# A two-layer encoder with expert retrieval: which engine adds the first tile's expert rows, where its projections stand, and latents squared tile by tile

## The chip, the cores and the metric

The kernel runs on one core of a Trainium2 chip. A core has five engines, each with its own instruction queue, which run beside one another and wait for one another by semaphores: TensorE (PE in the profile), VectorE (DVE), ScalarE (ACT), GpSimd (POOL) and SyncE (SP). The metric is the device time of one execution in microseconds; the median of three runs is given.

## The reference, cut to what matters

Two layers work on 512 tokens of 1024 values, in float32. Each layer does

```
h = rms_norm(x, g_mix);  z = h @ w_in                 # columns for four groups of heads
y = concat(rms_norm(attention_g(z)) for 4 groups)     # windowed, axial, dilated, latent (MLA)
x = x + y @ w_out
hf = rms_norm(x, g_ffn)
qry = hf @ w_q                                         # 8 heads, 2 halves of 128
s1, s2 = top-16 of qry_half @ sub_keys (128 keys each)
best, eidx = top-16 of the 256 sums, 16 experts a head
gate = softmax(best)
x = x + sum over 8 heads * 16 experts of gate * gelu(u[eidx] . hf) * v[eidx]
```

and a last RMS norm follows. Each token so needs 128 rows of a table with 16384 experts, in which u and v of an expert stand side by side (2 x 1024 floats, 8 KB). In the latent group the latents `c_q` (256 wide) and `c_kv` (128 wide) are RMS-normalised before they are used.

## The kernel before

The 512 tokens are four tiles of 128, one token a partition. A layer has two parts.

**Projections and attention.** TensorE works through 64 units, `u` (16 heads of 4 query tiles). For each, VectorE finds the maximum of the scores (`maxima`), ScalarE the exponentials (`probs`), TensorE turns them (`turn`), VectorE or ScalarE copies the result out of PSUM, and TensorE multiplies by the values (`product`). Other small work stands between units on VectorE, in the dictionary `between`: there the latents' squares (`c_squares`, L1100), their sums, the variance, the inverse of the root (which ScalarE takes in `root(l, ROOT_C, ...)`) and the norms, ahead of unit 13, in which the latents are needed. GpSimd rotates the keys and queries of two groups; its last operations (L442 to L447) run while the first units do.

**Expert rows.** A "row" `n` is one of 512 slots: tile `n // 128`, slot `s = n % 128`. For each row:

- GpSimd issues one indirect DMA (L460) that brings, for all 128 tokens of the tile, the expert in that slot, 8 KB each, into a buffer of a ring. The ring has six buffers while tile 0 is worked on and eight later. A buffer is used again once the row in it is worked off, in order.
- VectorE takes the dot product of u with the normalised tokens ("the dot", L1477).
- ScalarE takes its Gelu (L975), multiplies by the gate, which gives the weight (L979, semaphore `w_done`), and makes a diagonal matrix of it (L985).
- TensorE multiplies the diagonal by v and adds up in PSUM (L765). Rows for which `on_dve(n)` holds go another way: VectorE adds weight times v to the tokens (`add_row`, L1390), `DVE_LAG` rows behind the dot, and no diagonal is made.

While the rows of tile 0 run, work of the part before is left over and stands between them, in the functions `after_row` (TensorE, ScalarE) and `before_row` (VectorE), which go by the slot `s`:

- In steps 1 to 31, at odd `s`, TensorE does a quarter of an output projection of tiles 2 and 3 (`out_part`, L635, the names `("out", 4)` to `("out", 7)`); VectorE adds it to the tokens in `residual`, which frees its PSUM bank.
- `norm_turned("hT2", t)` turns the normalised tile `t` in two halves, each in a PSUM bank (L485); ScalarE copies them in `norm_out`. The normalising itself is a sum of squares on ScalarE (`squares`), a variance on VectorE, a root on ScalarE (with its own function table) and a multiplication on VectorE (`second_norm`).
- From `QRY_AT` on, each slot has two of the eight matmuls of a second projection (`queries_part`, L682) for tiles 1 to 3, 16 lists in 64 slots; ScalarE copies each out (`query_out`, L776). SyncE loads the weights of later lists into the room that comes free (12 loads), and behind the last it loads the first quarter of the next layer's `w_in`.
- VectorE searches tile 0's and tile 1's lists in small steps (`route`).

From `("out", 4)` on, these results share two PSUM banks in turn, in the order of `OUT_STEPS`; `begin` makes TensorE wait until the result before in the same bank is copied out. Each queue is worked off in the order written: a wait holds all that stands behind it on that engine.

Before the rows of tile 0 begin, the queries of that tile are projected and turned in five lists, which ScalarE copies out (`first_queries_out`, `first_queries_turned_out`); with the first lists alone the experts of rows 0 to 31 can be found, so the gathers of rows 0 to 5 start before the last lists are done.

Of the kernel before, what the change touches and what calls it, by code (L numbers as in the profile page):

```python
# [28 lines left out]
NT = SEQ // P  # L29
# [29 lines left out]
QRY_AT = 43  # L59
# [16 lines left out]
def on_dve(n):  # L76

    return n < 4
# [6 lines left out]
DVE_LAG = 3  # L85
# [16 lines left out]
             ("out", 3), ("q0", 2), ("q0", 3), ("q0T", 2), ("q0", 4), ("q0T", 3), ("q0T", 4), ("out", 4), ("hT2", 2),  # L102
             ("hT2", 3), ("out", 5), ("out", 6), ("hT2", 4), ("hT2", 5), ("out", 7), ("hT2", 6), ("hT2", 7)]
# [102 lines left out]
def trunk(nc, x, w_in, w_out, w_q, w_uq, w_ukv, subk, peer_uv, g_mix, g_ffn, g_group, g_final, g_c, g_qk,  # L206
          sink, rope, rope_m, masks, out):
    with ExitStack() as ctx:
# [258 lines left out]
        def _(pe):  # L467
            pe.wait_ge(ident_done, 1)
            for l in range(DEPTH):
# [225 lines left out]
                def after_row(t, s):  # L695

                    if t == 0:
# [3 lines left out]
                        elif s == 8:  # L701
                            norm_turned("hT2", 1, NT + 2)
                        elif s == 24:
                            norm_turned("hT2", 2, NT + 3)
                        elif s == 40:
                            norm_turned("hT2", 3, NT + 4)
# [66 lines left out]
        def _(act):  # L773
# [13 lines left out]
            for l in range(DEPTH):  # L787
# [86 lines left out]
                for u in range(UNITS):  # L874
# [4 lines left out]
                    if u == 6:  # L879
                        root(l, ROOT_C, 8, LATENTS)  # L880
# [32 lines left out]

                def after_row(t, s):

                    if t == 0:
                        if s == 0:
                            root(l, ROOT_2 + 1, 1, 1)
                        elif s == 9:
                            norm_out("hT2", 1)  # L920
                        elif s == 19:
                            freed(act, l, ("out", 5))
                            squares(2)
                        elif s == 20:
# [5 lines left out]
                        elif s == 118:  # L930
# [40 lines left out]
                for t in range(NT):  # L971
                    for s in range(SLOTS):
                        n = t * SLOTS + s
                        act.wait_ge(dot_done, l * ROWS + n + 1)
                        nc.scalar.activation(AGELU[:, s:s + 1], ADOT[:, s:s + 1], ACT.Gelu).then_inc(gelu_done, 1)  # L975
                        if n in ROUTE_OF:
                            act.wait_ge(gate_ready, l * ROUTES + ROUTE_OF[n] + 1)
                        act.wait_ge(gelu_done, l * ROWS + n + 1)
                        nc.scalar.activation(WGT[:, s:s + 1], AGELU[:, s:s + 1], ACT.Copy,  # L979
                                             scale=GATE[t % 2][:, s:s + 1]).then_inc(w_done, 1)  # L980
                        if not on_dve(n):
                            act.wait_ge(w_done, l * ROWS + n + 1)
                            if l * PE_ROWS[-1] + PE_ROWS[n] > NDIAG:
                                act.wait_ge(row_used, l * PE_ROWS[-1] + PE_ROWS[n] - NDIAG)
                            nc.scalar.activation(DIAG[:, PE_ROWS[n] % NDIAG, :], ID[:], ACT.Copy,  # L985
                                                 scale=WGT[:, s:s + 1]).then_inc(diag_ready, 1)
                        after_row(t, s)
# [7 lines left out]
        def _(dve):  # L995
# [41 lines left out]
            for l in range(DEPTH):  # L1037
# [122 lines left out]
                between = {0: c_squares, 2: c_sums_q, 4: c_sums_kv,  # L1160
                           5: lambda: variances([(4, 256), (4, 128)], LATENTS),
# [231 lines left out]
                def before_row(t, s):  # L1393

                    if t == 0:
# [5 lines left out]
                        elif s == 5:  # L1401
                            second_norm(1)
# [149 lines left out]
```

## Time and profile before

| | us |
|---|---|
| median of three runs | 3364.02 |
| the three runs | 3363.42, 3364.02, 3369.94 |
| the profiled execution's own time | 3361.93 |
| its span, first to last instruction | 3360.1 |

| engine | busy us | share |
|---|---|---|
| PE | 2862.6 | 85% |
| DVE | 1966.7 | 59% |
| ACT | 1243.2 | 37% |
| POOL | 1129.3 | 34% |

The trace has one line for each instruction with its start and duration, in microseconds from the start of the span. "Idle before" is how long the engine did nothing ahead of it, and what is named behind the arrow ended that. Durations of matmuls are modelled and overlap, so the distance from start to start is the measure. The DMA share counts the time that packets took, whether they moved or waited; GB/s counts bytes.

### The profile page before, as it was taken

How to read it: one execution, taken by the hardware profiler on the slowest of the kernel's cores; microseconds unless marked ns; L12 is line 12 of the kernel's file. 1: busy time of each engine (PE TensorE's matmuls, PEld its weight loads, DVE VectorE, ACT ScalarE, POOL GpSimd, SP SyncE). 2: the span in 40 equal slices, each digit the busy share in tenths (PEclk: the TensorE clock that was granted, in tenths of full speed). 3: DMA queues.
4: the chain of work that ended last, by engine and by line, in shares of the span. 5: the costliest groups of instructions: out<-in, count | busy, mean ns of one | idle time of the engine just before them, and what ended most of it. 6: DMA issues, size and time to landing. Idle time of an engine off the chain costs nothing.

```text
span 3360.1 us, 28617 instructions
## 1 busy us (share of the span) xinstructions
PE 2862.6 (85%) x7912; PEld 1292.1 (38%) x7912; DVE 1966.7 (59%) x4515; ACT 1243.2 (37%) x3766; POOL 1129.3 (34%) x1047
## 2 busy tenths in 40 slices
PE   8899999978777787777798999999787777777777
PEld 4576445523322332222245764454233223322222
DVE  1564774666855685544415657646778547855444
ACT  1253433333333333433313634433333333334333
POOL 1100443343443354333211003433444333443332
PEclk9999999999999999999999999999999999999999
DMA  4211899999999999999832128999999999999997
GB/s 177 82 51 51 331 401 390 374 421 421 421 422 421 421 418 421 421 422 421 365 114 82 51 90 340 402 389 365 422 421 422 421 421 420 420 420 422 422 421 327
DMA packets 166284, 1146.03 MB, mean 341 GB/s; under 512 B 21360, under 2 KB 21872, under 8 KB 33520
## 3 DMA queue, kind: packets, MB, share of 16 engines
q0 software_dynamic: 147456, 1073.81, 78.0%
q1 hardware_dynamic: 18672, 70.40, 5.5%
q8 instruction: 67, 1.10, 0.1%
q14 instruction: 89, 0.73, 0.1%
HBM read 1142.03 MB, written 2.10 MB: 341 GB/s over the span
## 4 chain that ended last, share of the span: by engine, by line
DMA 42%; PE 40%; DVE 11%; ACT 4%; issue 2%; POOL 1%; DVEq 1%; ACTq 0%; POOLq 0%
DMA WB<-in_peer_uv_dram,SH 19%; PE BK L765 16%; DMA QK<-in_peer_uv_dram,SH 12%; DMA HT<-in_peer_uv_dram,SH 8%; PE BK L501 6%; PE BK L682 5%; DMA SH<-in_peer_uv_dram,SH 3%; PE BK L597 3%; PE BK L576 3%; DVE WB L1477 3%; PE BK L635 2%; PE BK L655 2%; ACT SH L985 1%; PE BK L584 1%; DVE QK L1477 1%
## 5 line engine op out<-in xcount | busy, mean ns | idle before, releaser
L765 PE MATMUL BK<-WB,SH 128*128 128x512 f32 x2192 | 1075.8, 620 | 232.7 <-ACT SH L985 232.1
L1477 DVE CUSTOM_DVE_ANT_0 WB<-WB,H 128x1024 f32<-128x1024 f32 x552 | 673.8, 1224 | 526.1 <-DMA WB<-in_peer_uv_dram,SH 525.9
L460 POOL DMA_INDIRECT WB<-in_peer_uv_dram,SH x552 | 593.3, 1075 | 849.9 <-PE BK L765 815.1
L765 PEld LDWEIGHTS BK<-WB,SH 128*128 128x128 f32 x2192 | 395.4, 193 | 868.9 <-ACT SH L985 530.3
L975 ACT ACTIVATE SH<-SH 128x1 f32<-128x1 f32 x1024 | 206.9, 202 | 1379.3 <-DVE SH L1477 1377.9
L765 PE MATMUL BK<-HT,SH 128*128 128x512 f32 x768 | 377.2, 618 | 106.5 <-ACT SH L985 103.8
L985 ACT ACTIVATE SH<-ID,SH 128x128 f32<-128x128 f32 x1016 | 407.7, 401 | 33.2
L460 POOL DMA_INDIRECT SH<-in_peer_uv_dram,SH x140 | 144.6, 1033 | 623.6 <-DVE SH L1345 395.3
L1477 DVE CUSTOM_DVE_ANT_0 HT<-HT,H 128x1024 f32<-128x1024 f32 x192 | 234.7, 1225 | 181.8 <-DMA HT<-in_peer_uv_dram,SH 181.8
L765 PE MATMUL BK<-SH 128*128 128x512 f32 x552 | 271.8, 615 | 55.3 <-ACT SH L985 55.3
L765 PE MATMUL BK<-QK,SH 128*128 128x512 f32 x552 | 273.9, 619 | 47.3 <-ACT SH L985 47.0
L979 ACT ACTIVATE SH<-SH 128x1 f32<-128x1 f32 x1024 | 301.4, 294 | 34.2
L460 POOL DMA_INDIRECT HT<-in_peer_uv_dram,SH x192 | 196.0, 1021 | 292.9 <-PE BK L765 282.6
L765 PEld LDWEIGHTS BK<-HT,SH 128*128 128x128 f32 x768 | 133.9, 190 | 344.0 <-ACT SH L985 229.4
L1477 DVE CUSTOM_DVE_ANT_0 QK<-QK,H 128x1024 f32<-128x1024 f32 x140 | 171.5, 1225 | 146.5 <-DMA QK<-in_peer_uv_dram,SH 146.4
L1477 DVE CUSTOM_DVE_ANT_0 SH<-SH,H 128x1024 f32<-128x1024 f32 x140 | 171.2, 1223 | 109.9 <-DMA SH<-in_peer_uv_dram,SH 109.9
L460 POOL DMA_INDIRECT QK<-in_peer_uv_dram,SH x140 | 150.2, 1073 | 206.9 <-PE BK L765 196.9
L501 PE MATMUL BK<-WB,HT 128*128 128x488 f32 x512 | 211.0, 573 | 0.0
L682 PE MATMUL BK<-HT,WB 128*128 128x384 f32 x512 | 186.1, 486 | 0.0
L765 PEld LDWEIGHTS BK<-SH 128*128 128x128 f32 x552 | 99.2, 192 | 215.2 <-ACT SH L985 128.5
L765 PEld LDWEIGHTS BK<-QK,SH 128*128 128x128 f32 x552 | 99.3, 193 | 206.6 <-ACT SH L985 124.3
L1005 DVE COPY SH<-BK 128x512 f32<-128x512 f32 (+3 forms) x92 | 59.4, 647 | 181.0 <-PE BK L501 165.9
(151 smaller groups left out, 2424.9 us busy)
## 6 DMA issues: line engine op xcount, KB each, us to landing
WB<-in_w_q_dram SPq DMA_DIRECT2D x56, 512.0 KB, 7.8
WB<-in_w_in_dram SPq DMA_DIRECT2D x8, 1952.0 KB, 9.2
WB<-in_peer_uv_dram,SH POOLq DMA_INDIRECT x552, 15.1
QRY<-in_w_out_dram SPq DMA_DIRECT2D x2, 4096.0 KB, 13.0
QRY<-in_masks_dram SPq DMA_DIRECT2D x4, 1024.0 KB, 16.7
HT<-in_peer_uv_dram,SH POOLq DMA_INDIRECT x192, 15.3
SH<-in_peer_uv_dram,SH POOLq DMA_INDIRECT x140, 14.9
QK<-in_peer_uv_dram,SH POOLq DMA_INDIRECT x140, 15.2
```

The costliest lines, as they stand in the source:

```text
L460: nc.gpsimd.indirect_dma_start(out=RING[RING_AT[n]], out_offset=None, in_=table, in_offset=bass.IndirectOffsetOnAxis(ap=IDX[t % 2][:, s:s ...
L501: ins = nc.tensor.matmul(b[:, 0:ZC], HT[:, k, t * P:(t + 1) * P], WZ[c][:, k, :], start=(k == 0), stop=(k == KD - 1))
L576: nc.tensor.matmul(BK[:, t, ks], QT[0:w, i % 2, t * P:(t + 1) * P], keys[:, ks], start=True, stop=True).then_inc(s_full, 1)
L597: ins = nc.tensor.matmul(OUT[:, t, :], PT[:, u % 3, kt * P:(kt + 1) * P], v, start=(kt == key_tiles(u)[0]), stop=(kt == key_tiles(u)[-1]))
L635: ins = nc.tensor.matmul(b, HT[:, k, t * P:(t + 1) * P], WO[:, k, n * 512:(n + 1) * 512], start=(k == 0), stop=(k == KD - 1))
L655: ins = nc.tensor.matmul(b.rearrange("p (a n) -> p a n", n=P), HT[:, k, 0:P], wq[:, a0 % QB:a0 % QB + a1 - a0, k, :], start=(k == 0), stop ...
L682: ins = nc.tensor.matmul(b[:, 0:SEQ - P], WQ[WQ_FROM + i % QB][:, k, :], HT[:, k, P:SEQ], start=(k == 0), stop=(k == KD - 1))
L765: ins = nc.tensor.matmul(YV[t % 2][:, b, :], DIAG[:, PE_ROWS[n] % NDIAG, :], RING[RING_AT[n]][:, D + b * 512:D + (b + 1) * 512], start=(n ...
L975: nc.scalar.activation(AGELU[:, s:s + 1], ADOT[:, s:s + 1], ACT.Gelu).then_inc(gelu_done, 1)
L979: nc.scalar.activation(WGT[:, s:s + 1], AGELU[:, s:s + 1], ACT.Copy, scale=GATE[t % 2][:, s:s + 1]).then_inc(w_done, 1)
L985: nc.scalar.activation(DIAG[:, PE_ROWS[n] % NDIAG, :], ID[:], ACT.Copy, scale=WGT[:, s:s + 1]).then_inc(diag_ready, 1)
L1477: v.tensor_tensor_reduce(out=u, in0=u, in1=H[:, t, :], scale=1.0, scalar=0.0, op0=ALU.mult, op1=ALU.add, accum_out=ADOT[:, s:s + 1])\
```

## The change

- Rows 0 to 5 instead of 0 to 3 are added by VectorE, and beside them 16 more: every fourth of rows 44 to 107. They no longer go through TensorE. `DVE_LAG` falls from 3 to 2.
- ScalarE handles rows 0 to 3 before the copy of the last first-query list, and rows 4 and 5 before the last turned one.
- The turned tiles of `hT2` stand at steps 16, 32 and 43 instead of 8, 24 and 40, each behind two whole output projections, and the steps on ScalarE and VectorE that belong to them move along. The second projections start at slot 45 instead of 43.
- The latents' squares are four operations, in units 0 to 3, and what follows them stands one or two units later.

The lines in parentheses name the engine and stand for no code.

```diff
-QRY_AT = 43
+QRY_AT = 45
...
 def on_dve(n):
 
-    return n < 4
+    return n < 6 or 44 <= n < 108 and n % 4 == 0
...
-DVE_LAG = 3
+DVE_LAG = 2
...
 OUT_STEPS = [("out", 0), ("out", 1), ("hT2", 0), ("hT2", 1), ("out", 2), ("q0", 0), ("q0T", 0), ("q0", 1), ("q0T", 1),
-             ("out", 3), ("q0", 2), ("q0", 3), ("q0T", 2), ("q0", 4), ("q0T", 3), ("q0T", 4), ("out", 4), ("hT2", 2),
-             ("hT2", 3), ("out", 5), ("out", 6), ("hT2", 4), ("hT2", 5), ("out", 7), ("hT2", 6), ("hT2", 7)]
+             ("out", 3), ("q0", 2), ("q0", 3), ("q0T", 2), ("q0", 4), ("q0T", 3), ("q0T", 4), ("out", 4), ("out", 5),
+             ("hT2", 2), ("hT2", 3), ("out", 6), ("out", 7), ("hT2", 4), ("hT2", 5), ("hT2", 6), ("hT2", 7)]
...
 (TensorE, after_row)
-                        elif s == 8:
+                        elif s == 16:
                             norm_turned("hT2", 1, NT + 2)
-                        elif s == 24:
+                        elif s == 32:
                             norm_turned("hT2", 2, NT + 3)
-                        elif s == 40:
+                        elif s == 43:
                             norm_turned("hT2", 3, NT + 4)
...
 (ScalarE, attention)
-                    if u == 6:
+                    if u == 7:
                         root(l, ROOT_C, 8, LATENTS)
...
 (ScalarE, the body of the old loop over rows becomes row(n))
+                def row(n):
+
+                    t, s = n // SLOTS, n % SLOTS
+                    act.wait_ge(dot_done, l * ROWS + n + 1)
+                    nc.scalar.activation(AGELU[:, s:s + 1], ADOT[:, s:s + 1], ACT.Gelu).then_inc(gelu_done, 1)
...
 (ScalarE, after_row)
-                        if s == 0:
+                        if s == 6:
                             root(l, ROOT_2 + 1, 1, 1)
-                        elif s == 9:
+                        elif s == 17:
                             norm_out("hT2", 1)
-                        elif s == 19:
+                        elif s == 21:
                             freed(act, l, ("out", 5))
                             squares(2)
-                        elif s == 20:
+                        elif s == 22:
                             root(l, ROOT_2 + 2, 1, 2)
...
-                        elif s == 25:
+                        elif s == 33:
                             norm_out("hT2", 2)
-                        elif s == 35:
+                        elif s == 38:
                             freed(act, l, ("out", 7))
                             freed(act, l, ("q0T", len(FIRST_LISTS) - 1))
                             squares(3)
-                        elif s == 36:
+                        elif s == 39:
                             root(l, ROOT_2 + 3, 1, 3)
-                        elif s == 41:
+                        elif s == 44:
                             norm_out("hT2", 3)
...
                 freed(act, l, ("out", 3))
                 squares(1)
+                for n in range(4):
+                    row(n)
                 first_queries_out(4)
                 first_queries_turned_out(3)
+                row(4)
+                row(5)
                 first_queries_turned_out(4)
...
+                for n in range(ROWS):
+                    if n >= 6:
+                        row(n)
+                    after_row(n // SLOTS, n % SLOTS)
...
 (VectorE, attention)
-                def c_squares():
-                    freed(dve, l, ("z", ZCH * NT - 2))
-                    v.tensor_tensor(SCR_M, zc, zc, ALU.mult)
+                def c_squares(t):
+                    if t == 0:
+                        freed(dve, l, ("z", ZCH * NT - 2))
+                    v.tensor_tensor(SCR_M[:, t], zc[:, t], zc[:, t], ALU.mult)
...
-                between = {0: c_squares, 2: c_sums_q, 4: c_sums_kv,
-                           5: lambda: variances([(4, 256), (4, 128)], LATENTS),
+                between = {0: lambda: c_squares(0), 1: lambda: c_squares(1), 2: lambda: c_squares(2),
+                           3: lambda: c_squares(3), 4: c_sums_q, 5: c_sums_kv,
+                           6: lambda: variances([(4, 256), (4, 128)], LATENTS),
                            8: lambda: inverse(l, ROOT_C, 8, LATENTS),
...
 (VectorE, before_row; beside the lines shown, second_norm(1) 5 -> 9, residual(4) 11 -> 13, second_norm(2) 23 -> 25,
  residual(6) 28 -> 30, second_variance(3) 37 -> 40, second_norm(3) 39 -> 42, scores_here(5) 81 -> 83, gates(4) 121 -> 122)
-                        elif s == 19:
+                        elif s == 21:
                             residual(5)
-                        elif s == 21:
+                        elif s == 22:
                             second_variance(2)
-                        elif s == 22:
                             scores_here(3)
                             scores_here(4)
...
-                        elif s == 35:
+                        elif s == 38:
                             residual(7)
...
-                        if 82 <= s and s % 2 == 0:
-                            run(route[4][(s - 82) // 2:(s - 80) // 2])
+                        if 84 <= s and s % 2 == 0:
+                            run(route[4][(s - 84) // 2:(s - 82) // 2])
```

## Rows read from the trace of the kernel before

**Rows 1.** The page: the span, and the chain that ended last by engine.
```profile
span 3360.1 us, 28617 instructions
...
DMA 42%; PE 40%; DVE 11%; ACT 4%; issue 2%; POOL 1%; DVEq 1%; ACTq 0%; POOLq 0%
```

**Rows 2.** Busy time by stretch: PE, PEld, DVE, ACT, POOL, clock, DMA share, GB/s.
```profile
468.59:676.16 207.57, 206.64 (x568) 105.02 (x567) 116.56 (x263) 68.32 (x226) 78.48 (x71) 1.00 0.99 389
715.92:1676.49 960.57, 761.16 (x1597) 277.87 (x1597) 595.59 (x1306) 358.76 (x1169) 388.54 (x378) 0.98 1.00 418
2137.93:2341.40 203.47, 202.98 (x560) 103.70 (x560) 116.88 (x264) 68.46 (x226) 78.35 (x67) 1.00 0.99 383
```

**Rows 3.** DMA issues, 468.59 to 676.16 us: count, KB each, median us to landing.
```profile
WB<-in_w_q_dram SPq DMA_DIRECT2D x12, 512.0 KB, 7.4
WB<-in_w_in_dram SPq DMA_DIRECT2D x1, 1952.0 KB, 11.2
```

**Rows 4.** Timeline of PE between rows 43 and 112: start, duration, operation, [idle before].
```profile
552.15 1.88 PE L765 MATMUL BK<-WB,SH 128*128 128x512 f32 x4
553.87 1.45 PE L682 MATMUL BK<-HT,WB 128*128 128x384 f32 x4
555.16 1.88 PE L765 MATMUL BK<-WB,SH 128*128 128x512 f32 x4
```

**Rows 5.** Timeline of POOL, the gathers in that stretch.
```profile
554.31 0.94 POOL L460 DMA_INDIRECT WB<-in_peer_uv_dram,SH  x1 [2.07 <-PE BK L765]
557.31 0.94 POOL L460 DMA_INDIRECT WB<-in_peer_uv_dram,SH  x1 [2.07 <-PE BK L765]
```

**Rows 6.** Timeline of POOL, the gather of row 6.
```profile
357.06 1.68 POOL L460 DMA_INDIRECT SH<-in_peer_uv_dram,SH  x1 [11.62 <-DVE X L1390]
```

**Rows 7.** Timeline of ACT before row 0.
```profile
344.43 0.20 ACT L779 ACTIVATION_READ_ACCUMULATOR H<-X 128x1 f32 x1
351.65 0.58 ACT L776 COPY H<-BK 128x512 f32<-128x512 f32 x1 [7.03 <-PE BK L655]
...
353.59 1.28 ACT L975 ACT_TABLE_LOAD   x1
```

**Rows 8.** Timeline of DVE, the dot of row 2 and the add of row 0.
```profile
345.08 1.22 DVE L1477 CUSTOM_DVE_ANT_0 WB<-WB,H 128x1024 f32<-128x1024 f32 x1
...
355.51 1.28 DVE L1390 SCALAR_TENSOR_TENSOR X<-SH,X 128x1024 f32<-128x1024 f32 x1 [9.20 <-ACT SH L979]
```

**Rows 9.** Timeline of PE: row 4, and the turned halves at steps 8 and 24.
```profile
362.34 3.44 PE L765 MATMUL BK<-WB,SH 128*128 128x512 f32 x4 [4.01 <-ACT SH L985]
...
379.77 0.66 PE L485 MATMUL BK<-ID,H 128*128 128x128 f32 x4 [1.66 <-DVE X L1254]
...
424.81 0.66 PE L485 MATMUL BK<-ID,H 128*128 128x128 f32 x4 [2.72 <-DVE X L1254]
```

**Rows 10.** Groups of ACT, 468.59 to 676.16 us: busy, mean ns, idle before.
```profile
L776 ACT COPY QRY<-BK 128x384 f32<-128x384 f32 x16 | 7.7, 479 | 96.5 <-PE BK L682 96.5
```

**Rows 11.** Timeline of ACT, the weight of row 80.
```profile
581.81 0.29 ACT L979 ACTIVATE SH<-SH 128x1 f32<-128x1 f32 x1
```

**Rows 12.** Timeline of DVE, the dot of row 82.
```profile
578.75 1.21 DVE L1477 CUSTOM_DVE_ANT_0 WB<-WB,H 128x1024 f32<-128x1024 f32 x1
```

**Rows 13.** Timeline of POOL in the first attention units.
```profile
125.01 3.43 POOL L445 TENSOR_TENSOR SH<-SH,ROPE 128x1536 f32<-128x1536 f32 x1
128.58 4.77 POOL L447 TENSOR_TENSOR SH<-SH 128x1536 f32<-128x1536 f32 x1
```

**Rows 14.** Timeline of DVE there: the latents' squares.
```profile
126.14 3.91 DVE L1100 TENSOR_TENSOR HT<-SH 128x1536 f32<-128x1536 f32 x1
```

**Rows 15.** Timeline of PE there: the first product.
```profile
130.60 1.22 PE L597 MATMUL BK<-SH 128*128 128x128 f32 x4 [3.73 <-DVE SH L1005]
```

**Rows 16.** Busy time by stretch there: PE, PEld, DVE, ACT, POOL, clock, DMA.
```profile
131.00:136.00 5.00, 5.00 (x17) 3.67 (x17) 2.73 (x7) 1.31 (x4) 2.34 (x1) 0.50 1.02 411
```

More of the change, by code:

```diff
@@ L912, in exponents @@
                     nc.scalar.activation(GE[:, h0:h1], GE[:, h0:h1], ACT.Exp).then_inc(ge_ready, 1)
+                def row(n):
+                    t, s = n // SLOTS, n % SLOTS
+                    act.wait_ge(dot_done, l * ROWS + n + 1)
+                    nc.scalar.activation(AGELU[:, s:s + 1], ADOT[:, s:s + 1], ACT.Gelu).then_inc(gelu_done, 1)
+                    if n in ROUTE_OF:
+                        act.wait_ge(gate_ready, l * ROUTES + ROUTE_OF[n] + 1)
+                    act.wait_ge(gelu_done, l * ROWS + n + 1)
+                    nc.scalar.activation(WGT[:, s:s + 1], AGELU[:, s:s + 1], ACT.Copy,
+                                         scale=GATE[t % 2][:, s:s + 1]).then_inc(w_done, 1)
+                    if not on_dve(n):
+                        act.wait_ge(w_done, l * ROWS + n + 1)
+                        if l * PE_ROWS[-1] + PE_ROWS[n] > NDIAG:
+                            act.wait_ge(row_used, l * PE_ROWS[-1] + PE_ROWS[n] - NDIAG)
+                        nc.scalar.activation(DIAG[:, PE_ROWS[n] % NDIAG, :], ID[:], ACT.Copy,
+                                             scale=WGT[:, s:s + 1]).then_inc(diag_ready, 1)
                 def after_row(t, s):
                     if t == 0:
-                        if s == 0:
+                        if s == 6:
                             root(l, ROOT_2 + 1, 1, 1)
-                        elif s == 9:
+                        elif s == 17:
                             norm_out("hT2", 1)
-                        elif s == 19:
+                        elif s == 21:
                             freed(act, l, ("out", 5))
                             squares(2)
-                        elif s == 20:
+                        elif s == 22:
                             root(l, ROOT_2 + 2, 1, 2)
@@ L967, in _ @@
                 squares(1)
+                for n in range(4):
+                    row(n)
                 first_queries_out(4)
                 first_queries_turned_out(3)
+                row(4)
+                row(5)
                 first_queries_turned_out(4)
[L971 to L987, printed above, removed]
+                for n in range(ROWS):
+                    if n >= 6:
+                        row(n)
+                    after_row(n // SLOTS, n % SLOTS)
             act.wait_ge(layer_open, DEPTH + 1)
@@ L1400, in before_row @@
                             second_variance(1)
-                        elif s == 5:
-                            second_norm(1)
                         elif s == 6:
                             scores_here(2)
-                        elif s == 11:
+                        elif s == 9:
+                            second_norm(1)
+                        elif s == 13:
                             residual(4)
-                        elif s == 19:
+                        elif s == 21:
                             residual(5)
-                        elif s == 21:
+                        elif s == 22:
                             second_variance(2)
-                        elif s == 22:
                             scores_here(3)
                             scores_here(4)
-                        elif s == 23:
+                        elif s == 25:
                             second_norm(2)
@@ L1417, in before_row @@
                             gates(2)
-                        elif s == 28:
+                        elif s == 30:
                             residual(6)
-                        elif s == 35:
+                        elif s == 38:
                             residual(7)
-                        elif s == 37:
+                        elif s == 40:
                             second_variance(3)
-                        elif s == 39:
+                        elif s == 42:
                             second_norm(3)
@@ L1427, in before_row @@
                             gates(3)
-                        elif s == 81:
+                        elif s == 83:
                             scores_here(5)
-                        elif s == 121:
+                        elif s == 122:
                             gates(4)
```

2 lines of the change are left out of this document (1 added, 1 removed).

## The prediction

> **What bounds the kernel now.** I read the page first, then busy times by stretch, then the timelines of single engines where a stretch fell short. A layer is two things in a row: some 330 us of projections and attention, and then 512 gathers, one a row, each 128 experts of 8 KB. The chain that ended last is 42% DMA and 40% PE [rows 1], so neither bounds everywhere. From the dot of row 128 to that of row 511 of layer 0 the transfers bound: 383 rows in 960.57 us, 2.508 us a row, 418 GB/s, while PE works 761 us [rows 2]. From row 43 to row 112, where tile 0's second projections run between the rows, PE bounds instead: it is busy 206.64 of 207.57 us, and the transfers come to 389 GB/s [rows 2]. There the gathers start 3.00 us apart, each after 2.07 us of waiting for PE to give a buffer back [rows 5]. The DMA share reads 0.99 in that stretch as well [rows 2], so it does not tell the two apart; the rate does. Whatever brings row 112 forward brings the layer's end forward by as much, since all that follows goes at the pace of the transfers.
>
> **Rows on VectorE between the projections (16 a layer).** PE spends 1.72 us on a row's product (552.15 to 553.87) and 1.29 us on its quarter of a projection (to 555.16) [rows 4], 3.01 us together. Four rows cost it 12.03 us; with every fourth product gone, 10.3 us. Over the stretch PE needs 206.64 - 16 x 1.72 = 179.1 us. The transfers need 69 x 2.508 = 173.1 us for rows, 12 x 512 KB of weights and one of 1952 KB [rows 3], which at 418 GB/s are 15.05 and 4.78 us: 192.9 us. So the transfers bound next, and the stretch falls from 207.57 by 14.7 us. In layer 1, with no load for a further layer, it falls from 203.47 to 173.1 + 15.05 = 188.1, by 15.4 us. Off each I take 2 us: in the last 16 rows, when no weights load, PE's 10.3 us for four rows stand against 4 x 2.508 = 10.0, which is 1.2 us, and 0.8 us is for the first lumps. That leaves **12.7 and 13.4 us**. The bounds of this term are 0 (the transfers can go no faster beside two queues) and 15.4.
>
> VectorE pays 16 x 1.28 us (the add's duration, [rows 8]) on top of 116.56 us [rows 2], 137 us of some 193: hidden. Each add waits for ScalarE's weight. What stands behind it on VectorE are the dots, and every engine waits for those. In the old order ScalarE idled 96.5 us for PE ahead of the 16 copies of the projections [rows 10], so its weights came late: the one of row 80 ended at 581.81 + 0.29 [rows 11], 3.4 us after VectorE came to the place at which its add would now stand, the dot of row 82 at 578.75 [rows 12]. With PE no longer the slowest that lag should vanish, and I cost the wait at nothing; if it stays, see the third rival.
>
> **Rows 0 to 5.** The gather of row 6 waits 11.62 us for row 0's add [rows 6]. That add waited 9.20 us for ScalarE [rows 8], which copies first-query lists and only then loads its table (353.59, 1.28 us) [rows 7]; from there to the add's start are 355.51 - 353.59 = 1.92 us. Now ScalarE goes to row 0 behind the sum of squares that ends at 344.43 + 0.20, and the add can start at 346.55: **9.0 us earlier**, and the gather with it. VectorE has come to that place by 345.08 (the dot of row 2, ahead of which the add now stands, [rows 8]), so it waits about 1.5 us. What comes late instead: rows 0 to 3 stand ahead of the list copies of 351.65 [rows 7]; with two adds of 1.28 us between the dots, row 3's dot ends near 351.6 and the copies move by under 1 us. Row 5 stands ahead of the last copy, and its dot, four adds and four dots behind 346.55, ends near 346.55 + 4 x (1.28 + 1.22) = 356.6, so that copy and PE's last scores move by some 4 us. PE covers this: it idled 4.01 us before row 4 at 362.34 [rows 9], and rows 4 and 5 are no longer its.
>
> **The spread projections take part of it back.** The banks now go in pairs, so the second half of a turned tile needs the residual of the projection just before it: at step 16 PE waits for VectorE's step 21, at step 32 for its step 38, five and six rows ahead. Before, it was three rows (steps 8 and 11) and four (24 and 28), and PE idled 1.66 and 2.72 us there [rows 9], 0.55 to 0.68 us per row of waiting, since PE comes late anyway. The ring holds six rows, so a longer wait stops the gathers. Two rows more in each place cost 4 x 0.6 = 2.4 us by that ratio and 4 x 2.5 = 10 us if each row costs a whole transfer. I followed the buffers from row to row: the ring runs dry for about 3.5 us behind row 22 and 5.8 us behind row 38, and more PE time follows the first; less what the two old waits cost, I take 4.3 us, the nearer to the lower end. Front: 9.0 - 4.3 = **4.7 us a layer**, bounds -5 and 6.6. The lower one has the 10 us and 4 us more, for second_variance(2) at step 22 stands ahead of VectorE's dots, and the sum of squares it needs is queued on ScalarE behind the turned tile's copies, which wait for that same step 21.
>
> **The latents' squares.** The one operation takes 3.91 us [rows 14] and PE idles 3.73 us for the copy behind it [rows 15]; then PE runs at 0.50 of its clock, its lower level of 1.2 GHz, through 131 to 136 us [rows 16]. Split by tile, a quarter of 3.91 us is 0.98 us, and the copy would come 2.9 us sooner. But the row's end tells another tale: GpSimd's multiplication ends at 125.01 + 3.43 = 128.44 [rows 13] and VectorE's operation 1.61 us later, so most of its 3.91 us was waiting for GpSimd. The first quarter then still waits to 128.44 and saves 1.61 x 3/4 = 1.2 us; the second may wait for GpSimd's next operation, which takes 4.77 us [rows 13]. The sums and the root also come one step later, against the same reader at step 8, with two table loads of 1.28 us [rows 7] around the root. I take **1.0 us a layer**, bounds -2 and 4.
>
> The Trainium skill, "SBUF — State Buffer", section "SBUF: two separate sides", says that a VectorE operation with two SBUF inputs and a GpSimd operation that reads SBUF exclude each other for a whole instruction. By this rule the trace agrees, with 128.44 + 1.61 us, and splitting the squares cannot pass the first lock; without it the gain would be the 2.9 us.
>
> **The sum.** 2 x 4.7 + 12.7 + 13.4 + 2 x 1.0 = 37.5 us. The profiled execution took 3361.93 us, its span 3360.1 [rows 1]: 3324.4 us. The median of the three timed runs, 3364.02, is 2.1 above it, so I say **3327 us**.
>
> **Rivals.**
> - *The transfers were the bound between rows 43 and 112 already.* For it: the share of 0.99 [rows 2]. Against: the gathers are issued late, behind PE [rows 5]. Front and attention alone, 2 x 5.7 = 11 us: 3352. Chance 0.10.
> - *The long waits of PE empty the ring and the front turns into a loss of 5 us.* For it: six rows of waiting on a ring of six. Against: 9.0 us come first. 2 x (13 - 5 + 1) = 18 us: 3346. Chance 0.13.
> - *Slower: the adds stall VectorE.* If ScalarE stays behind PE, each add holds the dots, and four rows cost VectorE 4 x 116.56 / 69 = 6.8, + 1.28, + the wait. From a wait of 4.0 us on, this passes PE's old 12.03 us; at 5 us it is 13.1, 16 x 1.1 = 17 us lost a layer, 11 after the front and attention: 3364 + 2 x 11 = 3386. For it: 3.4 us at row 80. Against: that lag was PE's, which has 27.5 us less to do. Chance 0.05.
> - *Better on all parts:* nothing off the middle (15), front 6.6, attention 4: 2 x 25.6 = 51 us, 3313. Chance 0.12.
>
> **How the numbers follow.** The forecast has 0.60; its own range is 3316 to 3340. From no change a measurement tells 0.2%, 6.7 us. Forecast, better case, second rival and two thirds of the first are faster: 0.91. Within 0.2%: 0.04, the rest of the first. Slower: 0.05. The range reaches from a little under the better case to the second rival: 3308 to 3349.
>
> **What would show it.** Right: row 6's gather about 9 us nearer to row 0's; rows 43 to 112 near 195 us at some 415 GB/s, with gathers no longer one PE row apart; PE idle 4 us or more at steps 16 and 32 on the residual; four squares, the first held until GpSimd's operation ends. Wrong: adds preceded by several us of waiting for ScalarE; a rate still near 389 GB/s; row 43 no nearer to row 0.

## The result: 3345 us, on the side that was forecast, with half of the gain gone in the front

The changed kernel takes 3345.18 us, the median of four runs (3343.70 to 3347.76), against 3365.03 us of the kernel before beside it. The ratio is 0.9942, with a 95% interval of 0.9928 to 0.9956: 20 us faster. The forecast was 3327 us, from a sum of 37.5 us saved. The profiled execution took 3343.7 us, 18.2 us less than that of before, and the parts below are parts of these 18.2.

The page of the kernel after: its span, and the chain that ended last, by engine.

```profile
span 3341.9 us, 28311 instructions
...
DMA 45%; PE 36%; DVE 11%; ACT 4%; issue 2%; DVEq 1%; POOL 0%; ACTq 0%; POOLq 0%
```

Against [rows 1], PE's share of the chain went from 40 to 36% and that of the transfers from 42 to 45%. Where the time went is read by cutting each layer at four events that both traces have: the issue of row 0's gather, and the landings of rows 43, 128 and 511. A landing is the moment at which the gather's last bytes are reported as arrived.

| stretch, us after minus before | forecast, layer 0 / 1 | measured, layer 0 / 1 |
|---|---|---|
| up to the issue of row 0's gather (layer 1: from row 511 of layer 0) | -1.0 / -1.0 | -0.6 / +1.3 |
| row 0's gather to row 43's landing | -4.7 / -4.7 | **+2.8 / +3.7** |
| row 43's landing to row 128's | -12.7 / -13.4 | -11.8 / -15.6 |
| row 128's landing to row 511's | 0 / 0 | +0.6 / +1.5 |
| sum (of the unrounded values) | -37.5 | -18.2 |

**The middle came as worked out.** Busy time by stretch of the kernel after, from the dot of row 43 to that of row 112 in layer 0, from row 128 to row 511, and from row 43 to row 112 in layer 1; the columns are those of [rows 2].

```profile
471.01:660.95 189.94, 179.98 (x489) 90.38 (x490) 134.26 (x281) 66.59 (x214) 85.53 (x68) 0.99 1.01 417
706.27:1667.43 961.16, 762.76 (x1597) 278.38 (x1597) 595.60 (x1305) 358.80 (x1169) 386.64 (x378) 0.98 1.01 417
2134.04:2323.00 188.96, 179.44 (x488) 90.07 (x488) 133.95 (x280) 66.14 (x212) 86.56 (x68) 0.99 1.01 417
```

PE is busy 179.98 us (the forecast had 179.1) and has 10 us to spare; the transfers run at 417 GB/s where they ran at 389 and 383. The transfers bound here now. The load of `w_in` now runs behind row 112's dot, so the first stretch fell by 17.6 us and the next one, to row 128, grew from 39.8 to 45.3 us; the table above therefore counts to row 128. The DMA share went from 0.99 to 1.01 only, as the prediction said that it would not tell.

**The front did not.** Timeline of POOL in the kernel after: the gathers of rows 0, 6, 22, 23, 38 and 39.

```profile
330.46 1.12 POOL L460 DMA_INDIRECT SH<-in_peer_uv_dram,SH  x1 [198.59 <-DVE SH L1355]
...
347.52 1.67 POOL L460 DMA_INDIRECT SH<-in_peer_uv_dram,SH  x1 [2.69 <-DVE X L1400]
...
392.86 1.09 POOL L460 DMA_INDIRECT WB<-in_peer_uv_dram,SH  x1 [2.18 <-PE BK L765]
402.71 0.94 POOL L460 DMA_INDIRECT WB<-in_peer_uv_dram,SH  x1 [8.77 <-PE BK L765]
...
442.19 0.94 POOL L460 DMA_INDIRECT WB<-in_peer_uv_dram,SH  x1 [1.91 <-PE BK L765]
454.35 0.94 POOL L460 DMA_INDIRECT WB<-in_peer_uv_dram,SH  x1 [11.22 <-PE BK L765]
```

In the kernel before, row 0's gather stood here:

```profile
331.07 1.12 POOL L460 DMA_INDIRECT SH<-in_peer_uv_dram,SH  x1 [197.72 <-DVE SH L1345]
```

Row 6's gather stands 17.06 us behind row 0's; before it was 25.99 [rows 6]. Its wait of 11.62 us has become one of 2.69. So the 9.0 us of the early rows came (8.9), and row 22 still lands 8.3 us nearer to row 0's gather than before (7.5 in layer 1). Then two gathers wait 8.77 and 11.22 us for PE to free a buffer, and by row 43 all of it is lost and 2.8 us more.

What PE waited for, total, times and longest, layer 0, between 331 and 475 us of the kernel after:

```profile
PE BK L485 <- DVE X L1264: 12.6, 2, 7.7
```

Timeline of PE there: both halves of the turned tiles 1 and 2.

```profile
392.42 0.60 PE L485 MATMUL BK<-ID,H 128*128 128x128 f32 x4
397.97 1.11 PE L485 MATMUL BK<-ID,H 128*128 128x128 f32 x4 [4.95 <-DVE X L1264]
...
441.76 0.60 PE L485 MATMUL BK<-ID,H 128*128 128x128 f32 x4
450.04 1.11 PE L485 MATMUL BK<-ID,H 128*128 128x128 f32 x4 [7.68 <-DVE X L1264]
```

The second half of a turned tile needs the bank that `residual` (L1264) frees. In [rows 9] it waited 1.66 and 2.72 us; now 4.95 and 7.68 us. And the same half takes 1.11 us where it took 0.66: PE came out of both waits at a lower clock (its granted value is shown below). In layer 1 the two waits are 4.28 and 7.41 us.

### The profile page after: what moved, and what is told of

The parts are those of the page before. It is cut to its first block, busy times and chain, and to the rows that moved or that the text cites. A ratio compares the mean times of both kernels' runs of the same rounds, so it can differ in the third digit from the quotient of the medians.

```text
span 3341.9 us, 28311 instructions
## 1 busy us (share of the span) xinstructions
PE 2813.3 (84%) x7768; PEld 1267.6 (38%) x7768; DVE 2012.9 (60%) x4557; ACT 1234.4 (37%) x3730; POOL 1142.5 (34%) x1047
## 4 chain that ended last, share of the span: by engine, by line
DMA 45%; PE 36%; DVE 11%; ACT 4%; issue 2%; DVEq 1%; POOL 0%; ACTq 0%; POOLq 0%
DMA WB<-in_peer_uv_dram,SH 17%; PE BK L765 14%; DMA SH<-in_peer_uv_dram,SH 13%; DMA QK<-in_peer_uv_dram,SH 9%; DMA HT<-in_peer_uv_dram,SH 7%; PE BK L501 6%; PE BK L635 3%; PE BK L597 3%; DVE WB L1486 3%; PE BK L576 3%; PE BK L682 2%; ACT SH L928 1%; DVE SH L1486 1%; PE BK L655 1%; PE BK L584 1%
## 5 line engine op out<-in xcount | busy, mean ns | idle before, releaser
L765 PE MATMUL BK<-WB,SH 128*128 128x512 f32 x2088 | 1028.6, 622 | 239.4 <-ACT SH L928 238.6
L460 POOL DMA_INDIRECT WB<-in_peer_uv_dram,SH x552 | 609.1, 1103 | 846.0 <-PE BK L765 752.4
L765 PEld LDWEIGHTS BK<-WB,SH 128*128 128x128 f32 x2088 | 374.5, 193 | 858.6 <-ACT SH L928 543.2
L928 ACT ACTIVATE SH<-ID,SH 128x128 f32<-128x128 f32 x980 | 393.3, 401 | 32.1
L765 PE MATMUL BK<-SH 128*128 128x512 f32 x512 | 255.6, 622 | 61.8 <-ACT SH L928 61.8
L765 PEld LDWEIGHTS BK<-SH 128*128 128x128 f32 x512 | 92.0, 193 | 214.5 <-ACT SH L928 135.6
```

Source lines behind the costliest of these rows:

```text
L460: nc.gpsimd.indirect_dma_start(out=RING[RING_AT[n]], out_offset=None, in_=table, in_offset=bass.IndirectOffsetOnAxis(ap=IDX[t % 2][:, s:s ...
L765: ins = nc.tensor.matmul(YV[t % 2][:, b, :], DIAG[:, PE_ROWS[n] % NDIAG, :], RING[RING_AT[n]][:, D + b * 512:D + (b + 1) * 512], start=(n ...
```

## Experiments

The theory after the result: the two waits of PE for residual(5) and residual(7) cost the front some 12 us a layer, more than the 4.3 us taken for them. Four things could stand behind that price, or beside it: the length of the waits, the clock behind them, VectorE's own wait for the variance that the same steps hold up, or the new order as such. The times of different rounds are set side by side below; the kernel before, run beside each, took 3364.42 to 3365.03 us.

**The residuals earlier.** Only the two steps of VectorE move, so that PE again waits for a step three rows ahead.

```diff
-                        elif s == 21:
+                        elif s == 19:
                             residual(5)
...
-                        elif s == 38:
+                        elif s == 35:
                             residual(7)
```

> The changed kernel (median 3345.2 us) with residual(5) at VectorE's step 19 instead of 21 and residual(7) at step 35 instead of 38, nothing else. Theory A (TensorE's two waits for the residual, 4.95 and 7.68 us in layer 0, empty the ring of six and cost the front its gain): both waits fall below 2 us, the gathers of rows 23 and 39 come 4 to 8 us nearer to that of row 0, and the kernel takes 3328 to 3335 us. Rival B (VectorE's own wait of 4.37 us for second_variance(2), which holds the dots, is what costs): that wait stays, 3343 to 3346 us.

Measured: 3316.50 us (3315.67 to 3317.84), a ratio of 0.9859 [0.9842, 0.9875] to the kernel before; 28.7 us under the changed kernel and 11.5 us under the range of theory A. What PE waited for there, in the same stretch:

```profile
PE BK L485 <- DVE X L1264: 0.7, 1, 0.7
```

Of 12.6 us of waiting 0.7 are left, and none in layer 1. The gather of row 23 comes 7.3 us nearer to row 0's and that of row 39 15.9, where 4 to 8 were expected: the waits cost more than even this expectation had. Row 43 lands 14.5 and 14.9 us earlier behind row 0's gather than in the changed kernel, 11.7 and 11.2 us earlier than in the one before. The rest of the layer is as in the changed kernel. The price of the two waits is therefore 14.5 to 14.9 us a layer, against a version with hardly any, and this version is the fastest of all that ran.

**VectorE's wait for the variance.** In the kernel after, second_variance(2) (L1018) stands at step 22 ahead of the dots and waits 4.37 us for a sum of squares of ScalarE, as the lower bound of the front had it. Timeline of DVE there:

```profile
397.23 0.68 DVE L1264 TENSOR_TENSOR X<-X,BK 128x512 f32<-128x512 f32 x1
...
404.20 0.15 DVE L1018 TENSOR_SCALAR SS<-SS 128x1 f32<-128x1 f32 x1 [4.37 <-ACT H L779]
```

The experiment lets it stand two steps later, with what hangs on it.

```diff
-                        elif s == 22:
+                        elif s == 24:
                             second_variance(2)
+                        elif s == 22:
                             scores_here(3)
                             scores_here(4)
...
-                        elif s == 25:
+                        elif s == 28:
                             second_norm(2)
...
 (ScalarE)
-                        elif s == 22:
+                        elif s == 24:
                             root(l, ROOT_2 + 2, 1, 2)
```

> The changed kernel with second_variance(2) at VectorE's step 24 instead of 22, the root behind it at ScalarE's step 24 instead of 22 and second_norm(2) at step 28 instead of 25. VectorE's wait of 4.37 us goes; TensorE's waits for the residual stay. Theory A: the gather of row 23 is issued at the same distance from that of row 0 (72.2 us), 3343 to 3347 us. Rival B: 4 us a layer come back, 3335 to 3339 us.

Measured: 3344.64 us, 0.9944 [0.9927, 0.9960], the time of the changed kernel. Timeline of DVE and then of PE in this version:

```profile
408.18 0.15 DVE L1018 TENSOR_SCALAR SS<-SS 128x1 f32<-128x1 f32 x1
```

```profile
397.27 1.12 PE L485 MATMUL BK<-ID,H 128*128 128x128 f32 x4 [4.96 <-DVE X L1264]
...
448.21 1.11 PE L485 MATMUL BK<-ID,H 128*128 128x128 f32 x4 [7.12 <-DVE X L1264]
```

VectorE's wait is gone and PE's are about as long as before; the time moves by 0.5 us, inside the spread. That wait lay beside PE's: from row 22's landing to row 43's this version takes 1.0 us less in layer 0 and 0.1 us more in layer 1, where the prediction's lower bound had given the wait 4 us.

**The clock behind the waits.** Busy time by stretch of the kernel after: the stretch that holds both waits, and the 4 us behind each.

```profile
385.00:460.00 75.00, 62.37 (x149) 28.43 (x148) 50.02 (x145) 29.67 (x83) 23.12 (x24) 0.91 0.82 321
398.00:402.00 4.00, 4.00 (x8) 2.22 (x9) 1.83 (x3) 2.69 (x10) 0.00 (x0) 0.50 0.36 152
450.00:454.00 4.00, 3.96 (x9) 2.19 (x10) 2.81 (x10) 2.61 (x10) 0.00 (x0) 0.57 0.02 4
```

Behind each wait PE has rows ready, and no gather goes out until it has worked one off; just there its granted clock is 0.50 and 0.57, at and near its lower level of 1.2 GHz, while the transfers have come down to 152 and 4 GB/s. In layer 1 the first wait is shorter. The half behind it still takes 0.66 us, and the row behind that is slow, 3.24 us from its start to that of the next operation instead of 1.72:

```profile
2060.46 0.66 PE L485 MATMUL BK<-ID,H 128*128 128x128 f32 x4 [4.28 <-DVE X L1264]
2060.95 3.45 PE L765 MATMUL BK<-WB,SH 128*128 128x512 f32 x4
2064.19 2.06 PE L635 MATMUL BK<-QRY,HT 128*128 128x512 f32 x4
```

The prediction had seen the same in the attention [rows 16] and had no term for it here. The experiment gives PE products with a tile of zeros between the halves of tiles 1 and 2, so that it works while it waits; what they add to the row's sum is zero.

```diff
+        NIL = sb("NIL", [P, P])
...
+            v.memset(NIL[:], 0.0)
...
                     for n in range(2):
+                        if kind == "hT2" and n == 1:
+                            for _ in range({1: 5, 2: 8}.get(t, 0)):
+                                nc.tensor.matmul(YV[0][:, 0, :], NIL[:], GG[:, 0:512], start=False, stop=False)
```

> The changed kernel with matmuls of zeros, added to the sum that tile 0 keeps in PSUM, in the two places where TensorE waits for a residual: 5 at step 16, 8 at step 32, 0.86 us each, so that TensorE works through the wait. Their sum adds nothing. If the granted clock at 0.5 behind the waits (6.83 us each in layer 0) is what a good part of the loss comes from, rows 17 and 33 to 35 go at full speed, 2 us sooner behind each wait, 4 us a layer: 3336 to 3341 us. If only the wait counts: 3344 to 3348 us.

Measured: 3337.85 us (3333.11 to 3338.68), 0.9922 [0.9905, 0.9938], 7.3 us under the changed kernel. In the profiled execution, whose own time of 3333.11 us is the lowest of the four, row 43 lands 5.0 and 4.1 us sooner behind row 0's gather. Of that, 1.3 and 0.6 us were there at row 22, ahead of the first wait; the stretch from row 22's landing to row 43's is 3.7 and 3.5 us shorter. Timeline of PE in this version:

```profile
391.32 4.46 PE L483 MATMUL BK<-GG,NIL 128*128 128x512 f32 x10
396.52 0.66 PE L489 MATMUL BK<-ID,H 128*128 128x128 f32 x4 [0.74 <-DVE X L1269]
...
438.65 7.03 PE L483 MATMUL BK<-GG,NIL 128*128 128x512 f32 x16
445.79 0.66 PE L489 MATMUL BK<-ID,H 128*128 128x128 f32 x4
```

The wait is still there, filled with zeros, and the halves behind it take 0.66 us again. So of the 14.5 and 14.9 us of a layer some 3.6 are the clock's, which is also half of the 7.3 us, and some 11 the wait itself. Busy time by stretch, 385 to 460 us, of this version, and below it of the one with the residuals earlier:

```profile
385.00:460.00 75.00, 72.70 (x181) 32.16 (x179) 52.93 (x157) 33.86 (x92) 26.17 (x26) 1.00 0.88 343
```

```profile
385.00:460.00 75.00, 69.75 (x172) 30.59 (x171) 61.64 (x178) 37.29 (x101) 32.04 (x29) 1.00 1.00 399
```

The bytes tell the price once more: 321 GB/s in the changed kernel, 343 with PE kept busy, 399 with the waits gone. What 75 us at 321 GB/s move takes 60.3 us at 399: 14.7 us lost. PE's own busy time is no guide here, as it is highest where it multiplies zeros.

**The old order of the projections**, with everything else of the change (the early rows, the 16 rows, the squares): the turned tiles at steps 8, 24 and 40 again, each between two output projections, with their steps on ScalarE and VectorE.

```diff
-             ("out", 3), ("q0", 2), ("q0", 3), ("q0T", 2), ("q0", 4), ("q0T", 3), ("q0T", 4), ("out", 4), ("out", 5),
-             ("hT2", 2), ("hT2", 3), ("out", 6), ("out", 7), ("hT2", 4), ("hT2", 5), ("hT2", 6), ("hT2", 7)]
+             ("out", 3), ("q0", 2), ("q0", 3), ("q0T", 2), ("q0", 4), ("q0T", 3), ("q0T", 4), ("out", 4), ("hT2", 2),
+             ("hT2", 3), ("out", 5), ("out", 6), ("hT2", 4), ("hT2", 5), ("out", 7), ("hT2", 6), ("hT2", 7)]
...
-                        elif s == 16:
+                        elif s == 8:
                             norm_turned("hT2", 1, NT + 2)
```

> The changed kernel with the projections, the turned tiles and all steps that belong to them where the kernel before has them (turned tiles at steps 8, 24 and 40, residuals at 11, 19, 28 and 35); second_norm(1) at step 7, as at 5 it would wait for a root behind row 5. Rows 0 to 5, the 16 rows, slot 45 and the squares stay as changed. Theory A: the 9 us of rows 0 to 5 are kept, row 43 lands 6 to 10 us nearer to the gather of row 0, 3325 to 3333 us. Rival C (an early start of row 6 is worth nothing, since VectorE's steps and the ring limit the rows that follow in any order): 3340 to 3346 us.

Measured: 3324.66 us (3320.83 to 3326.05), 0.9878 [0.9862, 0.9894]. It is 20.5 us under the changed kernel, and 8.2 us over the version with the new order and the residuals earlier. So the new order is no loss by itself: the loss was in the place of the two residuals. Rival C is out.

**Without the 16 rows.** The change with `on_dve` for rows 0 to 5 alone.

```diff
-    return n < 6 or 44 <= n < 108 and n % 4 == 0
+    return n < 6
```

> The changed kernel with rows 0 to 5 alone on VectorE, the 16 rows between the second projections back on TensorE. If they are worth what the trace shows between the landings of rows 43 and 128 (11.8 us in layer 0, 15.6 in layer 1), 27 us come back: 3369 to 3376 us. Rival (the transfers bound that stretch anyway): 3344 to 3350 us.

Measured: 3375.72 us (3374.10 to 3380.03), 1.0030 [1.0019, 1.0041]. The rest of the change, taken alone, is 11 us slower than the kernel before, and the 16 rows are worth 30.5 us on top of it. Busy time by stretch in this version, from row 43 to row 112:

```profile
474.95:676.66 201.71, 200.64 (x544) 102.00 (x545) 115.90 (x264) 68.23 (x224) 74.89 (x67) 0.99 0.98 391
```

PE is busy 200.64 of 201.71 us and the transfers come to 391 GB/s: the old bound of [rows 2] is back. From row 43 to row 128 it takes 249.60 and 247.19 us, and 247.34 and 246.25 in the kernel before.

**The 16 rows alone**, added to the kernel before.

```diff
-    return n < 4
+    return n < 4 or 44 <= n < 108 and n % 4 == 0
```

> The kernel before with the 16 rows on VectorE and nothing else of the change. If the middle is a gain by itself: 3364 - 27 = 3337 us, 3333 to 3341. Rival (it needs the late slot 45 or the short lag, else the adds wait for ScalarE behind TensorE): 3350 to 3365 us.

Measured: 3340.16 us (3338.92 to 3343.45), 0.9925 [0.9909, 0.9942], 24.5 us under the kernel before. Rows 43 to 128 take 12.1 and 13.0 us less than there. The whole change gives 20 us: its runs (3343.70 to 3347.76) all lie above these, while the intervals of the two ratios still overlap. The rest of the change adds nothing to these 16 rows as it stands. As this version has the old lag of 3 and the old slot 43, the 16 rows need neither the lag of 2 nor slot 45; what these two do by themselves wasn't run.

**The squares whole**, with the steps behind them where they stood before.

```diff
-                    v.tensor_tensor(SCR_M[:, t], zc[:, t], zc[:, t], ALU.mult)
+                    v.tensor_tensor(SCR_M, zc, zc, ALU.mult)
...
-                between = {0: lambda: c_squares(0), 1: lambda: c_squares(1), 2: lambda: c_squares(2),
-                           3: lambda: c_squares(3), 4: c_sums_q, 5: c_sums_kv,
-                           6: lambda: variances([(4, 256), (4, 128)], LATENTS),
+                between = {0: lambda: c_squares(0), 2: c_sums_q, 4: c_sums_kv,
+                           5: lambda: variances([(4, 256), (4, 128)], LATENTS),
```

> The changed kernel with the latents' squares in one operation in unit 0, the sums, the variance and the root where the kernel before has them. Theory (VectorE is held until GpSimd's operation ends, whole or split, and the second quarter is held again): within 2 us, 3343 to 3347 us, with the operation at 3.9 us again. Rival (the split is worth 2.9 us and the clock, 3 to 4 us a layer): 3351 to 3353 us.

Measured: 3347.22 us (3343.94 to 3352.01), 0.9948 [0.9931, 0.9964]. That is 2.0 us more than the changed kernel, as the 1.0 us a layer had it, but the two spreads overlap, and the first gather of layer 0 moves by more than that between profiled executions: 330.34 to 332.77 us over the versions with the split, 331.07 to 332.92 over those without it. The size is not settled. What the split does is seen in the timelines of DVE and of POOL in the kernel after:

```profile
125.85 2.72 DVE L1109 TENSOR_TENSOR HT<-SH 128x384 f32<-128x384 f32 x1
...
129.83 2.45 DVE L1109 TENSOR_TENSOR HT<-SH 128x384 f32<-128x384 f32 x1
...
133.41 0.56 DVE L1109 TENSOR_TENSOR HT<-SH 128x384 f32<-128x384 f32 x1
```

```profile
124.73 3.43 POOL L445 TENSOR_TENSOR SH<-SH,ROPE 128x1536 f32<-128x1536 f32 x1
128.30 3.57 POOL L447 TENSOR_TENSOR SH<-SH 128x1536 f32<-128x1536 f32 x1
```

**The early rows late again.** The version with the residuals earlier, with ScalarE's rows 0 to 5 behind the last first-query copy and VectorE adding four of them, as before the change.

```diff
-    return n < 6 or 44 <= n < 108 and n % 4 == 0
+    return n < 4 or 44 <= n < 108 and n % 4 == 0
...
-                for n in range(4):
-                    row(n)
                 first_queries_out(4)
                 first_queries_turned_out(3)
-                row(4)
-                row(5)
                 first_queries_turned_out(4)
                 for n in range(ROWS):
-                    if n >= 6:
-                        row(n)
+                    row(n)
```

> The kernel with the earlier residuals (3316.5 us) with rows 0 to 3 on VectorE instead of 0 to 5, and ScalarE taking them behind the last first-query copy, as before; the rest as in that run. If the 9 us of the early start last to the end once the waits for the residuals are gone: the gather of row 6 some 26 us behind that of row 0 instead of 17, and 8 to 9 us a layer lost, 3332 to 3335 us. Rival (VectorE's steps limit the first rows, so that the start is made up for): 3317 to 3322 us.

Measured: 3328.86 us (3328.22 to 3330.67), 0.9891 [0.9874, 0.9907], 12.4 us over the version it was made from and between the two ranges that were expected. Row 6's gather (timeline of POOL) waits as in [rows 6]:

```profile
357.16 1.68 POOL L460 DMA_INDIRECT SH<-in_peer_uv_dram,SH  x1 [11.64 <-DVE X L1395]
```

It stands 26.01 us behind row 0's, not 17.05; at row 43 the difference is 6.4 and 7.6 us. So of the 9.0 us that the early rows give at row 6, some 7 a layer last to row 43 where nothing takes them back. The rest is made up on the way.

## Why the prediction came out as it did

**The bound, and where the gain is: right.** PE bounded rows 43 to 112 and the transfers the rest. Taking 16 products away brought 11.8 and 15.6 us, where 12.7 and 13.4 were worked out from a bound by the transfers; the stretch to row 112 of layer 1 took 188.96 us, 1.1 us less than the 190.1 that 203.47 less 13.4 make. The 15.6 of layer 1 pass the upper bound of 15.4 by a little, so the 2 us taken off there were not needed. Each edit alone says the same: the 16 rows give 24.5 us in the kernel before, and without them the rest gives none. The first rival, that the transfers bound already, is out.

**The adds at no cost: right.** Groups of ACT and then of DVE in the kernel after, 471 to 661 us.

```profile
L776 ACT COPY QRY<-BK 128x384 f32<-128x384 f32 x16 | 7.6, 473 | 13.8 <-PE BK L682 13.7
```

```profile
L1400 DVE SCALAR_TENSOR_TENSOR X<-WB,SH,X 128x1024 f32<-128x1024 f32 x11 | 14.1, 1284 | 0.9
...
L1400 DVE SCALAR_TENSOR_TENSOR X<-SH,X 128x1024 f32<-128x1024 f32 x5 | 6.4, 1285 | 0.4
```

ScalarE waits 13.8 us for PE ahead of the copies, where it waited 96.5 [rows 10], so its weights come in time, and the 16 adds wait 1.3 us in all. The third rival needed 4 us each.

**The early rows: right at their place, less further on.** 8.9 us against 9.0 at row 6. The sum carried the 9.0 on to row 43 in full; the last experiment has 6.4 and 7.6 us left there. Timeline of DVE in the kernel after, the add of row 0:

```profile
345.96 1.28 DVE L1400 SCALAR_TENSOR_TENSOR X<-SH,X 128x1024 f32<-128x1024 f32 x1 [1.39 <-ACT SH L922]
```

It waits 1.39 us for ScalarE, forecast about 1.5, and starts at 345.96, forecast 346.55.

**The step that failed: the 4.3 us of "The spread projections take part of it back".** The mechanism was named, with the steps (16 and 32), the residuals and the ring that runs dry; the term was mis-sized. The early rows and the order brought row 22 forward by 8.3 and 7.5 us, and from row 22's landing to row 43's the changed kernel took 11.1 and 11.2 us more than the kernel before, so that the front ended at +2.8 and +3.7 instead of -4.7. In place of the 4.3 us stand these 11: 11.3 and 11.4 for the dry ring, 5.8 and 6.2 for the rows behind it, less the 6.1 and 6.5 of the kernel before. The distances between landings say where they went, at 2.508 us for a row:

- The dry ring. While PE stands, all six buffers fill and no gather goes out. Row 23 landed 7.2 us behind row 22 and row 39 9.1 behind row 38 (6.6 and 9.8 in layer 1). Together that is 11.3 and 11.4 us lost, where the prediction had counted 3.5 and 5.8, 9.3 in all.
- The clock. With PE kept busy the same two distances lose 7.9 and 8.2 us, so 3.4 and 3.2 us are the clock's. The count had no place for it, though [rows 16] show the same fall behind a wait of 3.73 us [rows 15]; without it the count of 9.3 was a little too high.
- The rows behind the dry ring. From 9.3 the prediction came to 4.3 by taking off what the old waits cost. That part held: the other rows from 23 to 43 had lost 6.1 and 6.5 us in the kernel before, in layer 0 4.5 us of it at rows 31 to 34, and now these are on time but for 1.4 us at row 32. Instead, the rows right behind a dry ring come late, in layer 0 rows 24, 25, 26 and 40 by 1.0, 1.2, 1.7 and 1.1 us, 5.8 and 6.2 us with the rest. The prediction names it ("more PE time follows the first") and gives it no figure. PE cannot make it up, as it is busy without a break from the first wait to the second:

```profile
397.97:442.36 44.39, 44.39 (x104) 20.05 (x104) 32.23 (x107) 21.13 (x57) 15.56 (x16) 0.95 0.86 331
```

The ratio of 0.55 to 0.68 us per row of waiting [rows 9], to which the prediction leant, is refuted as well: four rows more lengthened PE's two waits from 4.38 to 12.63 us, 8.25 us, near the 10 us of whole transfers and far from the 2.4 us by the ratio. What PE's coming late covers is much the same in all four waits: their rows at 2.508 us each, less the wait, are 5.9, 7.3, 7.6 and 7.4 us. It does not grow with the wait.

The measured front lies inside the bounds of -5 and 6.6 us, near the lower one; the value taken was at the other end. The second rival priced the front as a loss of 5 us a layer and came to 3346 us, which is where the kernel stands. Its mechanism, a ring emptied by the long waits, is the one that the runs show. That its number fits to 1 us is in part luck: its 5 us had 4 for the variance, which cost about 1 us at most, and none for the clock, which cost some 3.6.

The Trainium skill, "TensorE: Matmul & The Clock Gate", section "HAM oscillation — how this bites in real kernels", says that a TensorE that waits too long between bursts of work falls back to half its clock and begins the next burst slowly. The trace agrees, with 0.50 behind the wait of 4.95 us and 7.3 us given back by products with zeros.

**The squares: right in kind, too small to measure in the time.** The first quarter was held to the end of GpSimd's operation (124.73 + 3.43 = 128.16; the quarter ended at 128.57), and the second by the next (128.30 + 3.57 = 131.87; ended at 132.28); the third, with GpSimd done, took 0.56 us, and so did the fourth. The prediction had allowed for both. The copy behind the first quarter came sooner by what was counted, 1.2 us: PE's first product waited 2.54 us for it, and 3.73 us before [rows 15].

```profile
129.13 1.20 PE L597 MATMUL BK<-SH 128*128 128x128 f32 x4 [2.54 <-DVE SH L1013]
```

The Trainium skill, "SBUF — State Buffer", section "SBUF: two separate sides", says that a VectorE operation with two SBUF inputs and a GpSimd operation that reads SBUF exclude each other for the whole instruction. The trace agrees twice, with each quarter ending 0.41 us behind GpSimd's operation.

**Why the range still held.** The time lies outside the forecast's own range of 3316 to 3340 us. It lies inside the whole range of 3308 to 3349, near its end, since that was drawn out to the second rival. The terms stood apart, each in its own stretch of the layer, so the miss of one, 15.8 us over both layers' fronts, stayed its own size: the middle was 1.3 us better than worked out, the attention 2.7 us worse, and rows 128 to 511 gave 2.1 us away that no term had. What takes these 0.6 and 1.5 us wasn't looked into. The attention of layer 1 takes 324.50 to 326.40 us over the changed kernel and its versions and 325.13 before, so its +1.3 us is not told apart from that scatter.

## What to carry to other kernels

Where a step is moved in one queue, count how far the step that it waits for in the other queue now stands, in rows, against the depth of the ring, and move that one as well: three rows of a ring of six cost next to nothing here, five and six cost 14.5 us a layer, and two numbers in VectorE's list made 3316.5 us of 3345.2. A cost per row read off short waits, which other work mostly covers, is no price for longer ones. A wait that empties a ring has three prices: the time in which nothing is fetched, the lower clock behind it, and the late rows that follow, if the engine has no slack to make them up. And look for one stretch with a single bound before judging a bundle of edits: the 16 rows alone gave no less than the whole bundle.

## What the runs showed of the hardware beyond what was expected

- Behind a wait of 4.95 us PE's granted clock was 0.50 just when it had to catch up: one turned half took 1.11 us there and 0.66 us when PE multiplied zeros in the wait. With the products with zeros the granted clock stayed at 1.00 (385 to 460 us), as it did with real work in the version with the residuals earlier.
- The transfers came to a stand because the ring was full: 4 GB/s between 450 and 454 us, as every buffer held a row that PE had not yet worked off and no gather went out from 442.19 to 454.35 us.
- GpSimd held VectorE operation by operation: 2.72 and 2.45 us for a quarter that took 0.56 us once GpSimd was done. Cutting the operation into four freed the last two quarters, not the first two. VectorE held GpSimd too: its operation of L447 took 4.77 us beside the whole square [rows 13] and 3.57 us beside a quarter, and ended 3.30 us behind VectorE's both times (133.35 - 130.05 and 131.87 - 128.57).
